# A recurrent state decayed on GpSimd, and other PSUM banks for v, in an eight-core encoder block

## What was changed

The state's decay moves into GpSimd, in place, behind U; VectorE only adds the bank. v of branch B goes to bank 3 instead of a bank of the ring of three, and the last two pairs rotate four banks where they rotated three. Of the squares for the input's norm, slice 1 has k = 4 and 6 on ScalarE instead of VectorE, and slice 2 has k = 4 to 7 on ScalarE instead of GpSimd. In the output stage a few steps change places.

```diff
             # GpSimd, state_in, behind U
+                pool.wait_ge(g_U, u_index(G))
+                pool.tensor_tensor(out=Gst[:, 0:nb, :], in0=Gst[:, 0:nb, :],
+                                   in1=dec[S % 2][:, 0:nb, tt:tt + 1].to_broadcast([128, nb, 128]),
+                                   op=ALU.mult).then_inc(g_Gd, 1)
...
             # VectorE, state
-                dve.wait_ge(a_dec, S + 1)
-                for b in range(nb):
-                    ins = dve.scalar_tensor_tensor(out=Gst[:, b, :], in0=Gst[:, b, :], scalar=dec[S % 2][:, b, tt:tt + 1],
-                                                   in1=pst[:, b, :], op0=ALU.mult, op1=ALU.add)
-                ins.then_inc(v_G, 1)
+                dve.wait_ge(g_Gd, u_index(G))
+                dve.tensor_tensor(out=Gst[:, 0:nb, :], in0=Gst[:, 0:nb, :], in1=pst, op=ALU.add).then_inc(v_G, 1)
...
             # squares: ScalarE's list (GpSimd's x_squares_g(2) is dropped, VectorE keeps k = 5 and 7 of slice 1)
-            x_squares(1, range(0, 4))
+            x_squares(1, (0, 1, 2, 3, 4, 6))
-            x_squares(2, range(0, 4))
+            x_squares(2, range(0, 8))
...
             # TensorE, pairs 6 to 13
-                pe.wait_ge(v_v, G0)
+                if p == 6:
+                    pe.wait_ge(v_v, G0)
+                else:
+                    pe.wait_ge(a_f, j0)
...
-                pe.wait_ge(a_f, j0 + 1)
-                v_rows(G0, bk[1])
+                if p == 6:
+                    pe.wait_ge(a_q, 16)
+                pe.wait_ge(v_v, G0)
+                v_rows(G0, 3)
...
-                v_rows(G1, bk[1])
+                v_rows(G1, 3)
...
             # TensorE, pairs 14 and 15, and units 0 to 7
-                v_rows(G0, 2)
+                v_rows(G0, v_bank(G0))
-                v_rows(G1, (2 + 9) % 3)
+                v_rows(G1, v_bank(G1))
...
 def unit_bank(n, q):
     if n < 8:
-        return (2 + [1, 5, 10, 14][n % 4] + q) % 3
+        return (2 + 18 * (n // 4) + [1, 5, 10, 14][n % 4] + q) % 4
     return (2 + 4 * (n - 8) + q) % 3

+def v_bank(G):
+    return (2 + 18 * ((G - 28) // 2) + 9 * (G % 2)) % 4
...
             # TensorE, the tail
-            y_proj(14, (a_gt, 2 * 11 + 1), (0,))
+            y_proj(14, (a_gt, 2 * 11 + 1))
             x1_cols(12)
-            y_proj(14, (a_gt, 2 * 11 + 1), (1,))
+            y_proj(15, None, (0,))
             gate_proj(12, (v_yn, 2 * 12 + 1))
-            y_proj(15, (v_yn, 2 * 13 + 1), (0,))
             x1_cols(13)
-            y_proj(15, (v_yn, 2 * 13 + 1), (1,))
+            y_proj(15, (v_yn, 2 * 13), (1,))
```

More of the change, by code:

```diff
@@ L215, in build_nc @@
             sem(n) for n in ("g_const", "v_lbd", "a_lbt", "v_c", "a_lnc", "v_const", "v_s0")]
-        v_xsq, g_xsq = sem("v_xsq"), sem("g_xsq")
+        v_xsq = sem("v_xsq")
         a_xsq, p_ssq, a_xln, a_xrs, v_hT = [sem(n) for n in ("a_xsq", "p_ssq", "a_xln", "a_xrs", "v_hT")]
@@ L224, in build_nc @@
         v_v, v_smk, v_G, v_u = [sem(n) for n in ("v_v", "v_smk", "v_G", "v_u")]
-        a_sq, a_rl, a_rs, g_U, g_oT, g_wab = [sem(n) for n in ("a_sq", "a_rl", "a_rs", "g_U", "g_oT", "g_wab")]
+        a_sq, a_rl, a_rs, g_U, g_Gd, g_oT, g_wab = [
+            sem(n) for n in ("a_sq", "a_rl", "a_rs", "g_U", "g_Gd", "g_oT", "g_wab")]
         p_za, p_zb, p_oa, p_ob, a_za, a_zb, v_ya, v_yb, g_yp = [
@@ L431, in _ @@
             pool.dma_start(out=wup, in_=wup_d).then_inc(d_wup, 16)
[L432 to L438, removed]
             for p in range(0, 14):
@@ L461, in _ @@
                 state_in(G0)
-                if p == 0:
-                    x_squares_g(2)
                 state_in(G1)
@@ L621, in tile_decays @@
                     act.wait_ge(v_G, 4 * (s - 1))
-                    act.wait_ge(g_U, u_index(4 * (s - 1) - 1))
+                    act.wait_ge(g_Gd, u_index(4 * (s - 1) - 1))
                 act.activation(out=dec[s % 2][:, 0:nb, f:4], in_=dl[s % 2][:, 0:nb, f:4], func=AF.Exp,
@@ L850, in _ @@
                     ne += 1
+                if t == 0:
+                    sum_gates(8)
                 y_squares(t)
-                sum_gates(8 + 2 * t)
+                if t >= 1:
+                    sum_gates(8 + 2 * t)
                 if t >= 1:
@@ L872, in _ @@
             cast_x1_halves(13)
+            y_square(15, 0)
             row_gates(12)
-            y_square(15, 0)
             copy_x1T(13)
@@ L1028, in _ @@
             block_scan(0, 0, 0, 2)
-            for k in range(4, 8):
-                if k % 2 == 0:
-                    dve.wait_ge(d_x[1][k // 2], 16)
+            for k in (5, 7):
+                dve.wait_ge(d_x[1][k // 2], 16)
                 dve.tensor_tensor(out=hT[1][:, k, :], in0=xT[1][:, k, :], in1=xT[1][:, k, :],
@@ L1073, in _ @@
                 mask_scores(G0)
-                copy_v(G0, 0 if hh < 8 else bk[1])
+                copy_v(G0, 0 if hh < 8 else 3)
                 h_columns(p, 1)
@@ L1083, in _ @@
                 mask_scores(G1)
-                copy_v(G1, 1 if hh < 8 else bk[1])
+                copy_v(G1, 1 if hh < 8 else 3)
                 if hh < 8:
@@ L1111, in _ @@
                 mask_scores(G0)
-                copy_v(G0, 2)
+                copy_v(G0, v_bank(G0))
                 weigh(n0)
@@ L1117, in _ @@
                 mask_scores(G1)
-                copy_v(G1, (2 + 9) % 3)
+                copy_v(G1, v_bank(G1))
                 weigh(n0 + 2)
@@ L1226, in x_sums @@
                 for k in range(8):
[L1227 to L1230, removed]
+                    if s == 1 and k in (5, 7):
+                        pe.wait_ge(v_xsq, (k - 3) // 2)
+                    elif s == 1 and k == 6:
+                        pe.wait_ge(a_xsq, 8 + 6)
                     else:
-                        pe.wait_ge(a_xsq, (0, 8, 12, 16)[s] + k + 1)
+                        pe.wait_ge(a_xsq, (0, 8, 14, 22)[s] + k + 1)
                     ins = pe.matmul(bankf(3 if s == 3 else 7), lhsT=ones, rhs=hT[s][:, k, :], start=(k == 0), stop=(k == 7))
@@ L1480, in unit @@
                         pe.wait_ge(g_oT, 16 + 4 * (s + 1))
[L1481 to L1485, removed]
+                    if n == 0:
+                        pe.wait_ge(v_v, 28)
+                    elif n < 8 and not after_v:
+                        pe.wait_ge(a_za, n)
+                    else:
+                        pe.wait_ge(a_zb, n)
                     mm_acc(bankf(bu[0]), [(Wza[:, fb, k, :], hT[s][:, k, :]) for k in range(8)]).then_inc(p_za, 1)
                 if 1 in products:
[L1488 to L1491, removed]
+                    if n >= 8 or after_v:
+                        if n >= 1:
                             pe.wait_ge(v_ya, n)
+                    else:
+                        pe.wait_ge(a_zb, n)
                     mm_acc(bankf(bu[1]), [(Wzb[:, fb, k, :], hT[s][:, k, :]) for k in range(8)]).then_inc(p_zb, 1)
@@ L1495, in unit @@
                     return
-                if after_v:
+                if n >= 8 or after_v:
+                    if n >= 1:
+                        pe.wait_ge(v_yb, n)
+                else:
+                    pe.wait_ge(v_ya, n)
+                mm_acc(bankf(bu[2]), [(Wa[:, k, fc], oT[s][:, k, :]) for k in range(4)]).then_inc(p_oa, 1)
+                if n >= 8:
+                    pe.wait_ge(a_za, n + 1)
+                elif after_v:
                     pe.wait_ge(v_v, 28 + 2 * (n // 4) + (n % 4) // 2 + 1)
-                elif n >= 1:
+                else:
                     pe.wait_ge(v_yb, n)
-                mm_acc(bankf(bu[2]), [(Wa[:, k, fc], oT[s][:, k, :]) for k in range(4)]).then_inc(p_oa, 1)
-                pe.wait_ge(a_za, n + 1)
                 mm_acc(bankf(bu[3]), [(Wb[:, k, fc], oT[4 + s][:, k, :]) for k in range(4)]).then_inc(p_ob, 1)
@@ L1508, in _ @@
                 if p == 14:
-                    pe.wait_ge(v_v, 28)
+                    pe.wait_ge(a_f, 24)
                 else:
-                    pe.wait_ge(a_zb, 4)
-                v_rows(G0, 2)
+                    pe.wait_ge(a_za, 4)
+                v_rows(G0, v_bank(G0))
                 scores(G0)
@@ L1520, in _ @@
                 scores(G1)
-                pe.wait_ge(a_zb, n0 + 2)
-                v_rows(G1, (2 + 9) % 3)
+                pe.wait_ge(a_za, n0 + 2)
+                v_rows(G1, v_bank(G1))
                 unit(n0 + 2, True)
@@ L1636, in unit_bank @@
     if n < 8:
-        return (2 + [1, 5, 10, 14][n % 4] + q) % 3
+        return (2 + 18 * (n // 4) + [1, 5, 10, 14][n % 4] + q) % 4
     return (2 + 4 * (n - 8) + q) % 3
+def v_bank(G):
+    return (2 + 18 * ((G - 28) // 2) + 9 * (G % 2)) % 4
 def y_banks(t):
-    return {12: (5, 6), 13: (0, 1), 14: (3, 4), 15: (0, 1)}[t] if t > 11 else (3, 4)
+    return {12: (5, 6), 13: (0, 1), 14: (3, 4), 15: (2, 0)}[t] if t > 11 else (3, 4)
 def gate_banks(t):
```

## The computation

```python
h = rms_norm(x, norm_pre)
qA, fA, iA, gA, qB, kB, vB, gB, aB, zA, zB = split(h @ w_in)
# per branch, chunk by chunk, with decay g:
#   S_t = diag(exp(log_g_t)) S_{t-1} + k_t v_t^T ;  o_t = S_t^T q_t
o_a = head_rms_norm(gated_linear_attention_chunked(q_a, k_a, iA, log_f)) * silu(gA)
o_b = head_rms_norm(gated_linear_attention_chunked(qB, kB, vB, log_alpha)) * silu(gB)
y = sigmoid(zA) * (o_a @ w_branch_a) + sigmoid(zB) * (o_b @ w_branch_b)
x = x + rms_norm(y @ w_out, norm_post)
e = rms_norm(p @ w_ple, norm_ple)
x = x + sigmoid(x @ w_ple_gate) * e
```

## Baseline

| what | value |
|---|---|
| time, median of 3 | 596.74 us |
| the profiled execution's own time | 594.86 us |
| its span on the slowest core | 593.3 us |
| TensorE matmul busy | 554.5 us (93%) |
| VectorE busy | 356.4 us (60%) |
| ScalarE busy | 348.9 us (59%) |
| GpSimd busy | 189.6 us (32%) |
| granted TensorE clock, mean on the slowest core | 0.991 |

### Its profile

How to read it: one execution, slowest core, us unless ns; L and a number is a source line. 1 busy time by engine, 2 the same in 40 slices (tenths; PEclk the granted TensorE clock), 3 DMA queues, 4 the chain that set the end, 5 groups by cost and what they waited for, 6 DMA issues and landing times.

```text
span 593.3 us, 10690 instructions; the slowest of 8 cores (590.1 to 593.3 us)
## 1 busy us (share of the span) xinstructions
PE 554.5 (93%) x2918; PEld 251.0 (42%) x2918; DVE 356.4 (60%) x612; ACT 348.9 (59%) x592; POOL 189.6 (32%) x190
## 2 busy tenths in 40 slices
PE   2869899999999999999999899999999999999986
PEld 0324344444444444444444344444444444444443
DVE  0467986987878776657334127444544546555567
ACT  5459798787777778888252534343443334444373
POOL 2010502343345443325232434233233343233110
PEclk9979899999999999999999999999999999999999
DMA  7987811049313574501922922315332143322523
GB/s 168 143 195 182 229 10 11 18 60 172 52 64 88 126 159 77 95 21 25 152 46 59 179 66 67 72 40 107 90 88 79 45 74 89 89 59 67 134 86 118
DMA packets 38888, 54.93 MB, mean 93 GB/s; under 512 B 27440, under 2 KB 28080, under 8 KB 37296
## 3 DMA queue, kind: packets, MB, share of 16 engines
q1 hardware_dynamic: 35088, 36.79, 23.9%
q0 software_dynamic: 3744, 17.47, 18.9%
HBM read 57.03 MB, written 8.39 MB: 110 GB/s over the span
## 4 chain that ended last, share of the span: by engine, by line
PE 74%; DMA 9%; issue 6%; DVE 4%; ACT 4%; SPq 1%; POOL 1%; DVEq 0%; ACTq 0%; POOLq 0%
PE bank L1220 50%; PE bank L1251 16%; DMA WAv<-w_A 3%; DMA xT<-xT 3%; DMA WAq<-w_A 2%; PE bank L1296 1%; PE bank L1282 1%; DVE yo L1141 1%; PE bank L1302 1%; PE bank L1268 1%; SPq L283 1%; PE bank L1233 1%; DMA ktA<-kT 1%; DMA x1T<-x1b 1%; PE bank L1315 1%
## 5 line engine op out<-in xcount | busy, mean ns | idle before, releaser
L422 POOL TENSOR_TENSOR ypT<-ta,tb 128x512 bf16<-128x512 f32 x32 | 41.0, 1281 | 95.0 <-DVE tb L1104 94.9
L1220 PE MATMUL bank<-hT,Wza 128*128 128x512 bf16 x256 | 60.5, 379 | 0.3 <-issue 0.3
L383 POOL TENSOR_TENSOR U<-Gst,dec 128x512 bf16<-128x512 f32 (+1 forms) x30 | 25.7, 858 | 108.8 <-DVE Gst L994 94.7
L1220 PE MATMUL bank<-hT,Wzb 128*128 128x512 bf16 x256 | 60.5, 379 | 0.0
L1220 PE MATMUL bank<-Wg,x1T 128*128 128x512 bf16 (+1 forms) x264 | 57.7, 372 | 0.7 <-DMA x1T<-x1b 0.7
L1220 PE MATMUL bank<-Wout,ypT 128*128 128x512 bf16 x256 | 57.9, 379 | 0.0
L1101 DVE TENSOR_TENSOR ta<-ta,bank 128x512 f32<-128x512 f32 x32 | 21.9, 685 | 51.8 <-PE bank L1220 43.1
L838 ACT ACTIVATE tg<-bank 128x512 f32<-128x512 f32 x31 | 18.5, 596 | 50.9 <-PE bank L1220 50.7
L1220 PEld LDWEIGHTS bank<-Wg,x1T 128*128 128x128 bf16 x264 | 25.6, 98 | 30.3 <-issue 1.7
L1220 PEld LDWEIGHTS bank<-hT,Wzb 128*128 128x128 bf16 x256 | 25.1, 98 | 30.2
L1220 PEld LDWEIGHTS bank<-Wout,ypT 128*128 128x128 bf16 x256 | 24.8, 98 | 30.0 <-issue 0.8
(11 more groups left out here) (150 smaller groups left out, 1136.1 us busy)
## 6 DMA issues: line engine op xcount, KB each, us to landing
xT<-xT SPq DMA_DIRECT2D x16, 512.0 KB, 7.7
xC<-x SPq DMA_DIRECT2D x16, 512.0 KB, 5.7
out<-yo SPq DMA_DIRECT2D x12, 512.0 KB, 3.8
stage<-w_ab SPq DMA_DIRECT2D x8, 512.0 KB, 4.4
Wza<-w_z POOLq DMA_DIRECT2D x2, 1024.0 KB, 9.9
Wzb<-w_z POOLq DMA_DIRECT2D x2, 1024.0 KB, 9.4
Wout<-w_out POOLq DMA_DIRECT2D x2, 1024.0 KB, 13.8
Wg<-w_g POOLq DMA_DIRECT2D x2, 1024.0 KB, 18.1
```

Of the source, the lines that this page charges most:

```text
L383: pool.tensor_tensor(out=U[G % 2][:, 0:nb, :], in0=Gst[:, 0:nb, :], in1=dec[S % 2][:, 0:nb, tt:tt + 1].to_broadcast([128, nb, 128]), op=AL ...
L422: pool.tensor_tensor(out=ypT[s % 2][:, fb, :], in0=ta[n % 2], in1=tb[n % 2], op=ALU.add).then_inc(g_yp, 1)
L1220: ins = pe.matmul(out, lhsT=l, rhs=r, start=(i == 0), stop=(i == n - 1))
```

## Timing with the edit

New time over old: 0.9981, so close to no change.

The changed kernel takes 594.58 us against 596.02 us before (medians of 20 runs each); the ratio is 0.9981 with a 95% interval of 0.9973 to 0.9990. That is about 1.1 us less by the ratio, 1.4 us by the medians. Forecast were 4 us.

The account below looks back on a forecast made before the run. TensorE was taken to bound the kernel (busy 554.5 of 593.3 us). Gains of 2 + 3 + 1 = 6 us, less 2 us for the squares, gave 4 us less than 596.7: 592.7 us, range 588.0 to 598.0.

Parts of the forecast that it names:

- the move of the decay: Recurrence: VectorE saves about 0.4 us a tile, GpSimd's added 1.1 us product is off the path; by itself worth nothing.
- the dangers: Strongest opposing case: ScalarE's added 3.6 us delay first gates, GpSimd products slow VectorE's scans, bank waits return; about 599 us.
- v in a bank of its own: v in bank 3: TensorE loses less to waits for tf and vb (2.0 and 1.6 us); counted as 2 us gain.
- Four banks in the last pairs: Last pairs: four banks remove most of TensorE's 4.5 us wait behind ta; counted as 3 us gain.
- The tail: Output stage: halves of tiles 14 and 15 fill part of the 2.2 us wait behind x1b; counted as 1 us gain.
- The squares: Slices 1 and 2: six squares, about 0.6 us each, move to ScalarE, already busy 33.24 of 40 us; 2 us loss.

## Review

### Why the prediction was right in its direction and wrong in its size

The forecast was 592.7 us, 4 us faster, with a range of 588.0 to 598.0; measured were 594.58 us against 596.02. The direction and the range held, the gain was about a third.

**The main cause: GpSimd's product is not off the path, since VectorE's own products are held up beside it.** The prediction gave the move of the decay nothing, because the decayed state is ready microseconds before VectorE adds to it. That part was right: the addition's idle time is 0.0 us. What failed is the step from "nobody waits for the product" to "it costs nothing". With the decay put back into VectorE and all else as changed, the kernel took 592.31 us, ratio to the kernel before 0.9911 against 0.9981; the decay moved alone made the kernel before slower, 598.63 us, ratio 1.0038. In the traces, between tiles 3 and 27, it costs 2.4 us alone and 3.0 us in the changed kernel (3.5 with it, 0.5 without).

The durations show how. Between 60 and 330 us VectorE saved 25.0 - 10.2 - 5.7 = 9.1 us on the state, but the 12 products kT of branch A rose from 708 to 1040 ns in the mean (8.1 to 12.3 us) and the two q products of branch B together from 17.8 to 19.5 us (the second from 1018 to 1274 ns, the first fell from 1215 to 1169). VectorE's busy time fell by only 3.1 us, and with the decay moved alone by nothing (356.8 us for 356.4).

One more product on GpSimd, of constants, with no reader and no wait, took kT to 1112 ns and the kernel to 600.66 us (1.0077). Fills on GpSimd of the same total length left kT at 708 ns and the time at 0.9998. So neither the wait nor GpSimd's being busy makes kT longer, but products that read SBUF on both engines at once. No run here separates the reading from the arithmetic; fills do neither. The Trainium skill says in "SBUF — State Buffer", section "Who interferes with whom", that it is the reading: a VectorE instruction with two SBUF inputs contends with a GpSimd instruction that reads SBUF, and not with one that only writes it. Both halves agree with the runs here, 1112 ns beside products and 708 beside fills.

GpSimd's later work has a part in it too. In branch A the fills cost 0.00 us and the products 1.83; in branch B, where GpSimd has more to do behind them, the fills cost 0.83 us of the products' 2.43, because they push GpSimd's next products under VectorE's. That is the same hold-up, one step later.

The prediction had this mechanism among the dangers, as products that slow VectorE's scans. The scans were the smaller part of it: their mean rose from 1230 to 1265 ns, since few of them run beside a product.

**Why this lies on the path.** The time saved and the time lost are not at the same place. kT and qT stand right ahead of the next gated output u in VectorE's list; ScalarE's squares of u come next, and behind them in its list aT, which TensorE needs. At the end of pair 9 (tile 19) of the changed kernel, timelines of VectorE, GpSimd, ScalarE and TensorE on one core:

```profile
214.35 2.97 DVE L953 TENSOR_TENSOR qT<-qs,cE 64x512 bf16<-64x512 f32 x1
217.34 0.69 DVE L954 TENSOR_TENSOR qT<-qs,cE 64x512 bf16<-64x512 f32 x1
...
213.36 0.62 POOL L389 TENSOR_TENSOR Gst<-Gst,dec 128x256 f32<-128x256 f32 x1
...
214.57 2.21 POOL L415 TENSOR_SCALAR Wa<-stage,hna 128x1024 bf16<-128x1024 f32 x2
...
219.50 0.60 ACT L634 ACTIVATE sqo<-bank 128x512 bf16<-128x512 f32 x1 [3.41 <-DVE u L1000]
...
220.73 0.38 PE L1433 MATMUL bank<-aT,wup 128*128 128x512 bf16 x1 [0.81 <-ACT aT L589]
```

And the same in the kernel before:

```profile
215.63 2.42 DVE L954 TENSOR_TENSOR qT<-qs,cE 64x512 bf16<-64x512 f32 x1
...
215.30 2.21 POOL L409 TENSOR_SCALAR Wa<-stage,hna 128x1024 bf16<-128x1024 f32 x2
...
220.23 0.60 ACT L638 ACTIVATE sqo<-bank 128x512 bf16<-128x512 f32 x1 [2.87 <-DVE u L1004]
```

The second qT, beside an idle GpSimd, takes 0.69 us; the first, beside GpSimd's scaling of the branch weights, took 2.42 us before and takes 2.97 now, because the decay pushes the scaling further under it: it started 0.33 us ahead of the qT and now starts 0.22 us behind it. u is late, ScalarE idles 3.41 us for it instead of 2.87, and TensorE 0.81 for aT. From u of tile 18 to u of tile 19 it is 7.36 us instead of 7.00, on every core. The waits behind aT and rstd are such waits; with the decay put back TensorE's waits from 165 to 230 us fall from 3.03 to 1.60 us.

**v in a bank of its own, forecast at 2 us, gave nothing.** With the banks and the tail alone changed (591.88 us), tile 27 comes 0.02 us earlier behind tile 3 than before. The waits behind tf did go, but the steps behind v give back what it gains: in one pair that was followed v starts 0.30 us sooner behind the scores, and the outputs and the state's product come 4.37 and 4.90 us behind them, with either bank. What else holds them was not followed. A wait that ends sooner is worth its length only if the next one does not end when it did.

**Four banks in the last pairs, forecast at 3 us, gave 2.6 us or 4.3, by the core,** between tile 27 and unit 9, in all four kernels that have them: 68.1 us, where the kernel before takes 70.7 us on five cores and 72.3 to 72.4 on three. What sets these two apart was not followed. The waits behind ta fell from 4.5 to 0.4 us, and a wait of 1.7 us behind VectorE's ta came instead. This was the step that held.

**The tail, forecast at 1 us, gave 0.05 us** in the changed kernel and 0.4 in the others with the new tail; the wait behind x1b stayed at 2.2 us.

**The squares, forecast as a loss of 2 us, cost little beside the decay and nothing measurable without it.** With the squares alone put back the kernel took 593.99 us against 594.58, and with the decay put back 592.31 us with the moved squares and 591.88 without; in both pairs the intervals of the ratios overlap. ScalarE did get its work, on one core at 32 to 34 and 58 to 60 us, ahead of the stretch from 60 to 100 us whose load the forecast went by, and TensorE its longer wait for Gt (2.74 us for 1.36). But GpSimd's four squares had held up VectorE as well (its lf takes 1.27 us instead of 0.69 beside them), which the forecast left out.

So the sum was +2 for v, +3 for the last pairs, +1 for the tail, -2 for the squares and 0 for the decay. Measured inside the cores they are 0, +2.6 or 4.3, +0.05, about 0 and -3.0 (-2.4 alone); the ratio gives 1.1 us in all. Without the moved decay the forecast of 592.7 us would nearly have been met, at 592.31 and 591.88 us, but by luck: v's 2 us and the squares' 2 us were both wrong and cancel.

### What to carry to other kernels

Before a VectorE step is moved to an idle GpSimd, look at what VectorE does at that moment: where it multiplies two tiles of SBUF, a GpSimd product beside it was paid for by VectorE here, whether anyone waits for the product or not. Read the mean duration of untouched instructions before and after; it shows this at once where the waits at the moved step show nothing. And a wait at a bank is worth its length only where the instructions behind it really come earlier: follow one pair through to its last step.

### What was not expected of the hardware

A product on GpSimd can cost time although it has no reader: 28.9 us of them (19.7 + 9.2) lengthened the kernel by 0.77%, and 28.4 us of fills by nothing that the time shows. In the kernel before, GpSimd's squares had this effect already, on one core (VectorE's lf and its tiny copy cs, then GpSimd):

```profile
59.42 1.27 DVE L942 TENSOR_TENSOR lf<-cE 128x512 f32<-128x512 f32 x1
60.62 1.00 DVE L905 COPY cs<-cE 128x8 f32<-128x8 f32 x1
...
58.98 6.04 POOL L437 TENSOR_TENSOR hT<-xT 128x512 bf16<-128x512 f32 x4 [22.80 <-DMA xT<-xT]
```

Elsewhere these two take 0.69 and 0.17 us. Sorted by what GpSimd does meanwhile, the traces show which of VectorE's instructions are held up: mean ns and count, eight cores, 60 to 280 us, beside at least 0.15 us of a GpSimd product or scaling, beside fills, or beside neither. The first two columns are of the changed kernel, the third of the one with spare fills.

| VectorE instruction | beside neither | beside a product | beside fills |
|---|---|---|---|
| kT of branch A, two SBUF inputs | 693 (8) | 1038 (88) | 681 (55) |
| lf, two SBUF inputs | 693 (142) | 1286 (8) | 692 (8) |
| the scan cE, two SBUF inputs | 1218 (124) | 1511 (24) | 1221 (24) |
| hT, two SBUF inputs | 742 (80) | 1345 (48) | 740 (32) |
| qT of branch B, two SBUF inputs | 684 (56) | 1641 (72) | 681 (32) |
| u, one input from a bank | 684 (134) | 683 (80) | none |
| masked scores, one input from a bank | 688 (64) | 686 (160) | 682 (48) |
| Gst + bank, one input from a bank | 680 (64) | 675 (48) | none |

What reads one of its two operands from a bank of PSUM was not touched, and that holds for the state's fused operation too, which was moved away: 340 ns beside neither and 338 beside a product, in the kernel before.
